# Asking for ScalarE's activation tables by hand in a two-layer hybrid decoder

## The edit

Two helpers are added and called at fixed places of ScalarE's program: one asks for the table set that has both Ln and Exp, the other for the one that has Silu.

```diff
@@ -904,6 +904,12 @@
                 if stage != 1:
                     evacuate(xT, xt_ready, XS_IN[stage // 2] if stage < 3 else None)
 
+            def exp_ln_tables():
+                act.preload_act_table_set("natural_log_exp_and_others")
+
+            def silu_tables():
+                act.preload_act_table(ACT.Silu)
+
             def rsqrt_start(l, step, v, r):
 
                 act.wait_ge(var_ok[l], step + 1)
@@ -950,6 +956,7 @@
                         split_hi(run, 5)
                     if g == 3:
                         split_hi(run, 6)
+                        exp_ln_tables()
                         act.wait_ge(gate_mm[l], 1)
                         act.wait_ge(in_const, 32)
 
@@ -989,10 +996,12 @@
                 copy(gT, bank[7][:, 0:T * ML_H].rearrange("p (t h) -> p t h", t=T)).then_inc(gtr_ev[l], 1)
                 fn(emT, bank[7][:, T * ML_H:2 * T * ML_H].rearrange("p (t h) -> p t h", t=T), ACT.Exp, scale=-1.0
                    ).then_inc(gtr_ev[l], 1)
+                silu_tables()
                 for half in range(2):
                     act.wait_ge(conv_y[l], half + 1)
                     fn(qk[:, half * ML_H:(half + 1) * ML_H, :], qk[:, half * ML_H:(half + 1) * ML_H, :], ACT.Silu
                        ).then_inc(conv_ok[l], 1)
+                exp_ln_tables()
                 for t in range(T):
                     act.wait_ge(vo_mm[l], t + 1)
                     copy(v_tok[:, t], bank[t][:, :]).then_inc(v_ev[l], 1)
```

## The computation

```python
def layer_norm(x, g, b):
    mu = jnp.mean(x, -1, keepdims=True)
    var = jnp.mean(jnp.square(x - mu), -1, keepdims=True)
    return (x - mu) * lax.rsqrt(var + LN_EPS) * g + b      # head_norm: the same without b, per head

for l in range(DEPTH):
    proj = x @ w_in[l]
    mq, mk, mv, mo, mi, mf, aq, ak, av, iq, ik, iw = jnp.split(proj, split_at, axis=-1)
    qk = jax.nn.silu(causal_conv(jnp.concatenate([mq, mk], -1), ml_conv_w[l], ml_conv_b[l]))
    hm = mlstm_chunkwise(...)                              # log_sigmoid(f), exp of the decay matrix
    hm = head_norm(hm, ml_norm_g[l])
    ml_out = jax.nn.sigmoid(mo) * hm
    at_out = dsa_attention(aq_r, ak_r, av_h, iq_r, ik_r, iw)   # ik layer-normed; softmax over the top 64
    mix = jnp.concatenate([ml_out, at_out], -1) @ w_out[l]
    x = layer_norm(ALPHA * x + mix, ln1_g[l], ln1_b[l])
    ffn = swiglu(x, ...) if l % 2 == 0 else moe_ffn(x, ...)    # swiglu: (silu(x @ wg) * (x @ wu)) @ wd
    x = layer_norm(ALPHA * x + ffn, ln2_g[l], ln2_b[l])
```

## Where the time went without the edit

| what | before |
|---|---|
| time, median of three (lowest to highest) | 1585.22 us (1584.37 to 1590.45) |
| span of the profiled execution | 1582.7 us |
| TensorE matmul busy | 1504.1 us (95%) |
| VectorE busy | 1197.0 us (76%) |
| ScalarE busy | 955.7 us (60%) |
| ACT_TABLE_LOAD on ScalarE | x36, 46.2 us, 1283 ns each |
| chain that ended last | PE 92%, DVE 4%, ACT 2%, issue 1% |

### Profiler output for the unedited kernel

The page is one execution under the profiler, slowest core; times in us unless marked ns, Lnnn a source line. Parts: engine busy times, 40 slices in busy tenths (PEclk is TensorE's granted clock), DMA queues, the critical chain, the costliest instruction groups (busy, mean ns, idle before and its releaser), DMA issues.

```text
span 1582.7 us, 18718 instructions
## 1 busy us (share of the span) xinstructions
PE 1504.1 (95%) x7042; PEld 1236.9 (78%) x7042; DVE 1197.0 (76%) x1183; ACT 955.7 (60%) x792; POOL 18.6 (1%) x26
## 2 busy tenths in 40 slices
PE   7999899998999799999989999989999999999995
PEld 7767788877767688788868878868887887887883
DVE  4865644536865598888878889868888888888886
ACT  5354444336354477677757767757776776776773
POOL 1000000000000000000000000000000000000000
PEclk9987899998998699999999999999999999999998
DMA  9433555636333299999979989979999999998991
GB/s 349 155 107 107 177 173 191 196 97 211 107 107 107 91 359 375 343 326 372 345 261 370 378 298 365 387 274 315 378 344 323 375 357 318 370 379 298 367 382 46
DMA packets 171349, 430.50 MB, mean 272 GB/s; under 512 B 6721, under 2 KB 23105, under 8 KB 154993
## 3 DMA queue, kind: packets, MB, share of 16 engines
q1 hardware_dynamic: 170256, 423.22, 74.9%
q0 software_dynamic: 992, 5.93, 1.0%
HBM read 428.08 MB, written 1.05 MB: 271 GB/s over the span
## 4 chain that ended last, share of the span: by engine, by line
PE 92%; DVE 4%; ACT 2%; issue 1%; POOL 0%; DMA 0%; DVEq 0%; POOLq 0%
PE bank L530 25%; PE bank L532 25%; PE bank L531 25%; PE bank L517 3%; PE bank L753 2%; PE bank L827 2%; PE bank L857 2%; PE bank L564 1%; PE bank L565 1%; PE bank L566 1%; DVE x_tok L1159 1%; PE bank L506 0%; DVE work L1362 0%; DVE x_tok L1160 0%; DVE split L1168 0%
## 5 line engine op out<-in xcount | busy, mean ns | idle before, releaser
L1168 DVE TENSOR_TENSOR split<-ring,split 128x2048 fp32r<-128x2048 f32 (+1 forms) x397 | 899.1, 2272 | 247.4 <-ACT split L925 246.8
L925 ACT CAST split<-ring 128x2048 fp32r<-128x2048 f32 (+1 forms) x397 | 753.3, 1898 | 264.0 <-PE bank L532 264.0
L530 PE MATMUL bank<-split,xs 128*128 128x512 f32 (+3 forms) x1248 | 491.7, 394 | 15.8 <-issue 9.8
L532 PE MATMUL bank<-split,xs 128*128 128x512 f32 (+3 forms) x1248 | 481.5, 386 | 0.0
L531 PE MATMUL bank<-split,xs 128*128 128x512 f32 (+3 forms) x1248 | 481.4, 386 | 0.0
L530 PEld LDWEIGHTS bank<-split,xs 128*128 128x128 f32 x1248 | 238.4, 191 | 62.4 <-issue 15.4
L532 PEld LDWEIGHTS bank<-split,xs 128*128 128x128 f32 x1248 | 237.1, 190 | 45.5
L531 PEld LDWEIGHTS bank<-split,xs 128*128 128x128 f32 x1248 | 237.8, 191 | 43.0 <-issue 1.2
L530 PE MATMUL bank<-split,hs 128*128 128x512 f32 x536 | 210.6, 393 | 1.4 <-DVE hs L1422 1.4
L532 PE MATMUL bank<-split,hs 128*128 128x512 f32 x536 | 209.0, 390 | 0.0
L531 PE MATMUL bank<-split,hs 128*128 128x512 f32 x536 | 208.9, 390 | 0.0
(11 more groups left out here) (193 smaller groups left out, 940.0 us busy)
## 6 DMA issues: line engine op xcount, KB each, us to landing
ring<-moe_gate SPq DMA_DIRECT2D x112, 1024.0 KB, 7.1
ring<-moe_up SPq DMA_DIRECT2D x112, 1024.0 KB, 7.2
ring<-moe_down SPq DMA_DIRECT2D x112, 1024.0 KB, 6.8
ring<-w_in SPq DMA_DIRECT2D x16, 1024.0 KB, 8.3
ring<-ffn_gate SPq DMA_DIRECT2D x11, 1024.0 KB, 5.1
ring<-ffn_up SPq DMA_DIRECT2D x11, 1024.0 KB, 5.1
ring<-ffn_down SPq DMA_DIRECT2D x11, 1024.0 KB, 5.1
ring<-w_out SPq DMA_DIRECT2D x8, 1024.0 KB, 4.9
```

The costliest lines, as they stand in the source:

```text
L530: mm(o, ah, hi[:, kk, cols], start=first and kk == 0, stop=False)
L532: r = mm(o, al, hi[:, kk, cols], start=False, stop=last and kk == k - 1)
L925: copy(run.parts(i)[0], run.raw(i)[:, 0:k * n].rearrange("p (k n) -> p k n", k=k)).then_inc(hi_ok, 1)
L1168: tt(lo, run.raw(i)[:, 0:k * n].rearrange("p (k n) -> p k n", k=k), hi.bitcast(F32), ALU.subtract).then_inc(lo_ok, 1)
```

## On the chip

Run time stayed within half a per cent, down by 0.23%.

| what | before | after |
|---|---|---|
| time, median of 20 runs (lowest to highest) | 1588.88 us (1583.44 to 1590.45) | 1584.22 us (1580.58 to 1586.46) |
| ratio to before | | 0.9977, 95% interval 0.9969 to 0.9986 |
| span of the profiled execution (its own time) | 1582.7 us | 1584.3 us (1586.07 us) |
| ScalarE busy | 955.7 us | 924.6 us |
| TensorE matmul busy | 1504.1 us | 1508.9 us |

The change makes the kernel faster by 0.23%, which is 0.0023 x 1588.88 = 3.7 us, between 2.2 and 4.9 us by the interval. (The two medians lie 4.7 us apart; the ratio rests on all runs, and their means, 1587.57 and 1583.96 us, lie 3.6 us apart.) More runs of before were taken than the three that the prediction knew, and their median is 3.7 us above the median of those three.

A forecast was written before the change was run, and what follows sets the result against it. The prediction took TensorE to bound the kernel, busy for 1504.1 of 1582.7 us. Its terms, 2.6 + 0.6 = 3.2 us (0.2%) with the other loads at zero, led to 1582.2 us, between 1578.5 and 1586.0.

The forecast's parts named there:

- 2.6 + 0.6 = 3.2 us: Gain forecast: 2.6 us from the headwise mLSTM norms of two layers, 0.6 us from VectorE's wait in the last layer norm.
- the head loop behind the norm is one chain: Behind the headwise mLSTM norm: Sigmoid load and head loop start 1.28 us earlier; two layers give 2.6 us.
- The hidden loads: Three layer norms between matmul stretches: VectorE goes from statistics to normalisation without a wait, so removing loads there gives nothing.
- The feared slower way: A load ahead of the copies of v or a split delays TensorE 1.28 us, both layers and dense part: about 1587 us.
- the number of loads: On ScalarE, 14 or 15 table loads of 36 remain; about 27 us goes, nearly all idle time of an engine with slack.
- the absolute time: Whole kernel after the change: 1582.2 us, between 1578.5 and 1586.0.

The follow-up runs named there:

- the second trace of before: The kernel before, unchanged, run once more as a kernel of its own: 1586.82 us against 1588.68 us, ratio 0.9988.

## Review

### Why the prediction was right, and which of its steps were off

**The main cause.** The kernel got faster because two waits of VectorE for a reciprocal square root, one in the headwise mLSTM norm of each layer, lost a 1.28 us table load between Ln and Exp (the wait went from 1.97 to 0.69 us), and because the last layer norm lost 0.67 us in the same way. That was predicted as 2.6 + 0.6 = 3.2 us. Measured are 3.7 us by the ratio of 0.9977 (2.2 to 4.9 us by its interval), and 3.38 us between two traces of the same group of runs, from the headwise norm of layer 0 to the last norm. With five loads instead of none at that one place in each layer and nothing else changed, the kernel took 1598.65 us against 1588.68 us before the change, a ratio of 1.0063: 12.9 us of added wait in the trace, about 13.7 us more than the changed kernel. So what stands between Ln and Exp there is paid about one for one, summed over the two layers.

**Each term.** With the load taken out at the headwise norms alone, the trace was 2.12 us shorter than before over that stretch, against 2.6 predicted. With everything changed but those norms it was 0.91 us shorter; the last norm explains 0.67 of it. The two add up to 3.0 of the 3.38 us. No run takes the rest apart. By layers the steps of 1.3 us each did not show: in traces of the same group of runs, before and after the change, layer 0's gain was 0.46 us at its first layer norm and 0.01 us at the headwise norm of layer 1 (359.29 against 359.28 us between the two norms), and everything else came up behind that. So the step that the head loop behind the norm is one chain, which passes 1.28 us on in each layer, was off. TensorE's clock differs between such traces in the stretches behind the heads (0.72 before and 0.63 after from 134 to 138 us in layer 0), and that the two layers came to about 2.6 us in sum is in part luck. With five loads there, which make 5.15 us more of wait in each layer than before the change, two traces of the shorter group are apart by 5.9 us in layer 0 and by 5.5 us behind it, so there both layers paid.

**The hidden loads.** It was said that the loads in the three layer norms between matmul stretches give nothing, as VectorE does not wait for the Exp there. This held: 11 loads, 14.1 us of ScalarE time, were put back there and at the indexer's key norm, and the same stretch of the trace changed by 0.04 us (1472.28 against 1472.24 us; two traces of one program differed by 0.16 us there), the median being 1584.51 us.

**The feared slower way came at one place, and small.** It was that a load ahead of the copies of v, or ahead of a split, delays TensorE by 1.28 us in both layers and at the dense part. A load now stands ahead of the copies of v, and they come 1.4 us later after the second Silu (87.26 - 84.89 = 2.37 us against 84.96 - 84.00 = 0.96 us). But the load only changed places with the copies: before, that Silu starts at 84.00 us and the mLSTM Exp at 87.32 us, after, at 84.89 and 88.22 us, 3.3 us apart in both. The trace shows no wait of TensorE there. At the end of the dense part a load at 354.47 us delays a split of weights, VectorE comes to the layer norm later, and TensorE waits 6.37 us for the norm's result where it waited 5.98 us. That is 0.39 us once, a term that the sum left out, and not 1.28 us. The 1587 us given for this way does not follow from its own terms: three delays of 1.28 us less 3.2 us won would be 0.6 us over before.

**What was off: the number of loads.** The prediction counted 36 loads, of which 14 or 15 would remain, and about 27 us of ScalarE time to go. The 36 are one line's. There were 40; 15 remain and 25 went: 51.3 - 19.2 = 32.1 us. Three of the four missed stood at the heads of the turns of the experts' loop. In its second turn ScalarE loads a set at 792.81 us and one more ahead of the Silu at 807.31 us in the trace of before. The Trainium skill (ScalarE activation tables: per-element evaluation and per-set limits, section Table sets in the compiler and the runtime) says that loads are placed block by block, and the trace agrees: the second and third turn begin with one although the turn before left Silu's set in place. The sum did not hang on this count as long as these loads lie in ScalarE's slack, which no run tested by putting them back.

**What was off: the absolute time.** 1582.2 us was given and 1584.22 us measured, inside the range of 1578.5 to 1586.0. (The median of three, 1585.22 us, less 3.2 us is 1582.0 us.) The gain was about right; the base was low. Runs of this kernel fall into two groups, near 1585 and near 1589.5 us before the change, and the median of three, 1585.22 us, stood in the lower one, while the median of 20 was 1588.88 us. From that median the same gain would have given 1585.7 us.

**What a load costs.** The Trainium skill (ScalarE: Activation LUTs, section What ACT_TABLE_LOAD costs) gives 1283 ns for the load and some 1380 ns more for a drain at every switch of sets. The first figure is what the traces show. The second is not seen here: five loads in a row between the Ln and the Exp, four of them to the other set, start 1.28 to 1.29 us apart, and the Exp begins 0.01 us after the last. By the page's total the two norms would have given 5.3 us, an estimate from its figure; the trace gives 2.6 us at the spot.

**How sure this is.** The price of a load at the headwise norms, both layers together, is shown by timed runs (1.0063 against 0.9977). The split into 2.1 to 2.5 us for the norms and 0.7 us for the end rests on traces, one execution each. The timed runs put both parts higher, and more than the whole together: 3.2 and 3.9 us in the two groups of runs with the headwise norms alone, 1.0 and 1.7 us with everything but them, against 3.5 and 4.9 us with all of it. Timed medians can't carry the split: one and the same program, timed twice in one comparison, came out at 0.9972 and 0.9988, and the unchanged kernel against itself at 0.9988 with an interval that ends at 0.9999. A gain of 0.23% is about twice that.

### What to carry to other kernels

Ask of each table load which engine waits for the function behind it, not how many loads there are: here 3 of the 25 that were taken out carried most of the 3.7 us, and 11 put back cost 0.04 us. Ask the same of each load that is moved: the one put ahead of a split in the dense part made TensorE wait 0.39 us longer. In a short serial passage such as an rsqrt made of Ln and Exp, keep both functions in one set. Before subtracting two profiled spans that differ by less than half a per cent, see whether they belong to the same group of runs, and compare a stretch between two marks with its granted clock beside it.

### What the runs showed of the hardware that I had not expected

The same program gave traces of 1582.7 and 1586.8 us of span, 4.1 us apart, more than the whole gain of the change. The largest step, 1.5 us, comes at the end of layer 0's dense part. Near 334 us TensorE resumes after a wait of 2.36 us for VectorE. In one trace its matmuls then go on at the pace of before the wait, and the granted clock from 330 to 346 us is 1.00. In the other they are slow for some 3 us, and it is 0.89. Of the eight traces kept, the two of the shorter group of runs have 1.00 there and the six of the longer group 0.89. The rest of the difference lies in three more stretches behind waits and behind the attention heads at half clock, as between 490 and 497 us, where the granted clock was 1.00 in one and 0.67 in the other. The start differs too. TensorE's timeline, kernel before, first trace:

```profile
15.32 0.42 PE L532 MATMUL bank<-split,xs 128*128 128x368 f32 x1
15.58 0.33 PE L530 MATMUL bank<-split,xs 128*128 128x368 f32 x1
```

and the changed kernel, in the same series of matmuls:

```profile
17.19 0.48 PE L532 MATMUL bank<-split,xs 128*128 128x368 f32 x1
17.49 0.34 PE L530 MATMUL bank<-split,xs 128*128 128x368 f32 x1
```

The matmuls go from 0.51 to 0.33 us at 15.5 us in one and at 17.4 us in the other, where the change has not yet touched anything, and that alone puts the changed kernel 0.9 us behind by 19 us. The clock column gives 1.00 here in both traces, so the step is read from the matmuls. The start does not sort the two groups of runs: the second trace of before is of the longer group, and its headwise norm begins as early as in the first (101.68 and 101.70 us). The Trainium skill (TensorE: Matmul & The Clock Gate, section What's actually happening) says that the number of slow matmuls at a kernel's start differs from run to run; these traces agree, with 12 slow ones of this series in the first and 18 in the second.

A table load that is not needed is still carried out: the one asked for in layer 1 ahead of the gates takes its 1.28 us at 392.44 us although the set was loaded at 354.47 us and nothing replaced it. But five requests for the same set with nothing between them left a single load.
